# Own homes for the first weights, the convolution's root behind the output projection, and no block choice in the first two chunks

## The edit

It has three parts.

- The first fifteen A tiles each get a buffer of their own: the five B buffers, the four A buffers, three new ones in a stretch of memory that is free at the start, and three tiles borrowed from later work (`MTC1`, `XT0`, `XT1`). Six loads are issued at once, and nine more as the first tokens are normalised. B loads take a B buffer after the A tile in it is done with, and later A loads use the four A buffers in turn.
- The convolution's output goes into the output projection without its root. The root, now one column of 4 values to a partition, is kept; the attention's scale is multiplied by it, and the norm behind the projection cancels it, with epsilon times the mean added to that norm's mean.
- In chunks 0 and 1 importance sums, choice of blocks and the bias from it are left out, and the compressed branch's value product has 65 columns for 128.

```diff
+ALL = 16 * 64 // CH
...
-    between = [(7, (0.8, ("pick", c, 0)))]
+    between = [(7, (0.8, ("pick", c, 0)))] if c >= ALL else []
...
-    between = [(4, (1.5, ("bias", c, 0))), (5, (0.8, ("pick", c, 1))), (0, (1.5, ("bias", c, 1)))]
+    between = [(4, (1.5, ("bias", c, 0))), (5, (0.8, ("pick", c, 1))), (0, (1.5, ("bias", c, 1)))] if c >= ALL else []
...
+FIRST_A = ("WB0", "WB1", "WB2", "WB3", "WB4", "WA0", "WA1", "WA2", "WA3", "WX0", "WX1", "WX2", "MTC1", "XT0", "XT1")
...
-    ahead = {"A": NA, "B": NB}
...
+    home, before_in, last_in, slot_next = {}, {}, {}, {}
+    for name, use in [("A", u) for u in slot_order["A"]] + [("B", u) for u in slot_order["B"]]:
+        i = slot_order[name].index(use) if len(home) < N_A else (len(home) - N_A if name == "A" else len(home) - len(slot_order["A"]))
+        home[use] = FIRST_A[i] if name == "A" and len(home) < N_A else "W%s%d" % (name, i % (NA if name == "A" else NB))
+        before_in[use] = last_in.get(home[use])
+        last_in[home[use]] = use
+        if before_in[use]:
+            slot_next.setdefault(slot_end[before_in[use]], []).append(use)
...
-            for ct in range(4):
-                ins = pe.matmul(ps[:, :], ones[:], YSQ[:, ct, :], start=(ct == 0), stop=(ct == 3))
+            for tt in range(4):
+                for ct in range(4):
+                    ins = pe.matmul(ps[:, tt:tt + 1], YSQ[:, ct, tt * 128:(tt + 1) * 128], mean[:, :], start=(ct == 0), stop=(ct == 3), skip_group_check=True)
...
-        def act_csum(c):
-            act.wait_ge(*ev.at("consts"))
-            act.wait_ge(*ev.at("mm", "ysum", c))
-            act.activation(out=RB[:, :], in_=SC.of("ysum", c)[:, :], func=AF.Sqrt, bias=EPSC, scale=1.0 / 512).then_inc(
-                *ev.up("act_root", "bank_read", "ysum", c))
...
+            if t[0] == "ya":
+                pool.tensor_tensor(SUMS[:, col:col + 1], SUMS[:, col:col + 1], POWER[:, :], ALU.pow).then_inc(*ev.up("pool_mean", "inverse", *t))
+                pool.wait_ge(*ev.at("inverse", *t))
+                pool.wait_ge(*ev.at("root", t[1]))
+                pool.tensor_tensor(RS[:, col:col + 1], SUMS[:, col:col + 1], CR[t[1] % 2][:, t[2]:t[2] + 1], ALU.mult).then_inc(*ev.up("pool_root", "rstd", *t))
...
+        def pool_csum(c):
+            pool.wait_ge(*ev.at("bank_read", "ysum", c))
+            if c > 1:
+                pool.wait_ge(*ev.at("rstd", "out", 0, c - 2, 3))
+            pool.tensor_tensor(CR[c % 2][:, :], CM[c % 2][:, :], HALF[:, :], ALU.pow).then_inc(*ev.up("pool_conv", "root", c))
+            pool.tensor_scalar(CE[c % 2][:, :], CM[c % 2][:, :], EPS, None, ALU.mult).then_inc(*ev.up("pool_conv", "root", c))
...
-            for use in slot_order["A"][:NA]:
+            for use in slot_order["A"][:6]:
                 pool_load(use)
...
+                if stage == "unit" and a[:2] == ["a", 0]:
+                    for use in slot_order["A"][6 + 9 * a[2] // 4:6 + 9 * (a[2] + 1) // 4]:
+                        pool_load(use)
...
-                if stage == "rope" and a == [0, 1]:
-                    for use in slot_order["B"][:NB]:
-                        pool_load(use)
...
+                dve.wait_ge(*ev.at("bank_read", "conv", c, ct, 2))
+                if ct == 0 and c > 1:
+                    dve.wait_ge(*ev.at("mm", "out", 0, c - 2, 3, 1, 3))
+                elif ct == 0 and c == 1:
+                    borrowed(dve, "MTC1")
+                dve.tensor_scalar(MTC[c % 2][:, ct, :], Y[:, ct, :], gcols[:, 32 + ct:33 + ct], None, ALU.mult).then_inc(*ev.up("dve_mixed", "mixed", c, ct))
 
         def dve_csum(c):
-            dve.wait_ge(*ev.at("bank_read", "ysum", c))
-            dve.reciprocal(RB[:, :], RB[:, :]).then_inc(*ev.up("dve_rstd", "conv_rstd", c))
-            dve.wait_ge(*ev.at("conv_rstd", c))
+            dve.wait_ge(*ev.at("mm", "ysum", c))
             if c > 1:
-                dve.wait_ge(*ev.at("mm", "out", 0, c - 2, 3, 1, 3))
-            for ct in range(4):
-                dve.scalar_tensor_tensor(out=MTC[c % 2][:, ct, :], in0=Y[:, ct, :], scalar=gcols[:, 32 + ct:33 + ct], in1=RB[:, :],
-                                         op0=ALU.mult, op1=ALU.mult).then_inc(*ev.up("dve_mixed", "mixed", c, ct))
+                dve.wait_ge(*ev.at("root", c - 2))
+            dve.tensor_scalar(CM[c % 2][:, :], SC.of("ysum", c)[:, 0:4], EPS, None, ALU.add).then_inc(*ev.up("dve_cmean", "bank_read", "ysum", c))
...
-            n = 128 if br == "cmp" else 65
+            n = 128 if br == "cmp" and c >= ALL else 65
...
-            if br == "cmp":
+            if br == "cmp" and c < ALL:
+                dve.tensor_tensor(ya, po3[:, :, 0:64], w4, ALU.mult).then_inc(*ev.up("dve_mix", "bank_read", "o", *t))
+            elif br == "cmp":
```

More of the change, by code:

```diff
@@ L443, in lay_out @@
             slot_end[use] = n
-    ahead = {"A": NA, "B": NB}
[L445 to L450, removed]
+    home, before_in, last_in, slot_next = {}, {}, {}, {}
[6 more added lines that the diff above has]
+            slot_next.setdefault(slot_end[before_in[use]], []).append(use)
+    ring_of = {use: name for name in "AB" for use in slot_order[name]}
     kept = set()
@@ L495, in lay_out @@
         P = ring("P", [sb("P%d" % i, [128, CH], BF16) for i in range(4)])
-        W = {"A": [sb("WA%d" % i, [128, 2048], BF16) for i in range(NA)], "B": [sb("WB%d" % i, [128, 2048], BF16) for i in range(NB)]}
-        SUMS = sb("SUMS", [128, 48], F32); RS = sb("RS", [128, 48], F32); POWER = sb("POWER", [128, 1], F32)
+        W = {"WA%d" % i: sb("WA%d" % i, [128, 2048], BF16)[:, :] for i in range(NA)}
+        W.update({"WB%d" % i: sb("WB%d" % i, [128, 2048], BF16)[:, :] for i in range(NB)})
+        W.update(MTC1=MTC[1][:, :, :].rearrange("p k t -> p (k t)"), XT0=XT[0][:, :].bitcast(BF16), XT1=XT[1][:, :].bitcast(BF16))
+        CM = [sb("CM%d" % i, [128, 4], F32) for i in range(2)]; CR = [sb("CR%d" % i, [128, 4], F32) for i in range(2)]; CE = [sb("CE%d" % i, [128, 4], F32) for i in range(2)]
+        HALF = sb("HALF", [128, 4], F32); SUMS = sb("SUMS", [128, 48], F32); RS = sb("RS", [128, 48], F32); POWER = sb("POWER", [128, 1], F32)
         junk = sb("junk", [128, D], BF16)
@@ L515, in lay_out @@
             YSQ = sb("YSQ", [128, 4, CH], BF16, st_v); XIN = sb("XIN", [128, CH], F32, st_v)
-            TAP = sb("TAP", [128, CH], F32, st_v); RB = XIN
+            TAP = sb("TAP", [128, CH], F32, st_v)
         st_a = ExitStack()
@@ L540, in lay_out @@
                 MM = sb("MM", [128, 2, D], F32, st_m)
+                W.update({"WX%d" % i: sb("WX%d" % i, [128, 2048], BF16, st_m)[:, :] for i in range(3)})
         POST = TH
@@ L552, in w_of @@
         def w_of(*use):
-            name, i = slot_at[use]
-            return W[name][i % ahead[name]]
+            return W[home[use]]
         def front(n):
@@ L689, in pe_score @@
                     pe.wait_ge(*ev.at("moved", c, 0))
-                    if g == 0:
+                    if g == 0 and c >= ALL:
                         pe.wait_ge(*ev.at("bias", c, 0))
-                else:
+                elif c >= ALL:
                     pe.wait_ge(*ev.at("bias", c, g))
@@ L724, in pe_value @@
             if br == "cmp":
-                v, n = VCMP[:, j, g, :], 128
+                n = 128 if c >= ALL else 65
+                v = VCMP[:, j, g, 0:n]
             else:
@@ L870, in act_square @@
                 act.wait_ge(*ev.at("sumsq", *squares[-1]))
-            act.activation(out=junk[:, 0:n], in_=src, func=AF.Square, accum_out=SUMS[:, col:col + 1]).then_inc(
+            act.activation(out=junk[:, 0:n], in_=src, func=AF.Square, scale=(512 if t[0] == "ya" else D) ** -0.5, accum_out=SUMS[:, col:col + 1]).then_inc(
                 *ev.up("act_square", "sumsq", *t))
@@ L1026, in act_xs @@
             act.wait_ge(*ev.at("mm", "xs", c, h, mt))
+            if (c, h, mt) == (0, 0, 0):
+                borrowed(act, "WX0", "WX1", "WX2")
             act.activation(out=PX[2 * h + mt][:, :], in_=B.of("xs", c, h, mt)[:, :], func=AF.Exp, scale=1.0 / 16).then_inc(
@@ L1047, in act_load @@
         def act_load(q, use):
-            name, i = slot_at[use]
-            array, row = slot_source(name, use)
+            array, row = slot_source(ring_of[use], use)
             q.wait_ge(*ev.at("kept", array, row))
             w_ready(q, use)
-            q.dma_start(out=w_of(*use)[:, :], in_=keep_d[array][row]).then_inc(*ev.up("kept_w%s_slot%d" % (name, i % ahead[name]), "w", *use, by=16))
+            q.dma_start(out=w_of(*use), in_=keep_d[array][row]).then_inc(*ev.up("kept_to_" + home[use], "w", *use, by=16))
         def scalar_program():
@@ L1056, in scalar_program @@
                 for use in slot_next.get(n - 2, ()):
-                    if use not in first_load and slot_at[use][0] == "A":
+                    if use not in first_load and ring_of[use] == "A":
                         act_load(act, use)
@@ L1099, in w_ready, with w_given_back @@
         def w_ready(eng, use):
```

(82 more changed lines are left out.)

4 lines of the change are left out of this document (1 added, 3 removed).

## What the kernel has to compute

```python
def rmsnorm(x, g):
    y = xf * lax.rsqrt(jnp.mean(xf * xf, axis=-1, keepdims=True) + EPS)
    return (y * g.astype(jnp.float32)).astype(x.dtype)
...
    z = cg * xin                      # short convolution, 3 taps, 512 channels
    return bg * zc
...
    imp = jnp.einsum("bgrqk,ks->bgqs", p_c, slc_map)
    imp = jnp.where(forced, FORCE, jnp.where(future, -FORCE, imp))
    _, sel = lax.top_k(imp, n_sel)    # 16 blocks of 64 tokens
...
    mixed = jnp.concatenate([rmsnorm(y_conv, norm_conv_out), rmsnorm(y_att, norm_attn_out)], axis=-1)
    h = h + rmsnorm(mixed @ w_out, norm_mix_post)
```

## Baseline

| | |
|---|---|
| measured times | 2815.47 and 2976.42 us |
| profiled execution | 2813.53 us, span 2812.2 us |
| cores | 2800.5 to 2812.2 us, granted clock 0.946 to 0.952 |
| TensorE busy | 2438.9 us (87%) |
| VectorE busy | 1468.0 us (52%) |
| ScalarE busy | 1442.2 us (51%) |
| chain that ended last | PE 66%, DVE 16%, ACT 6%, issue 5%, DMA 5% |

### Profiler output for the unedited kernel

One profiled execution on the slowest core, in us unless ns is written; L12 is line 12 of the kernel. 1 busy time (PEld: TensorE's weight loads), 2 busy tenths in 40 slices (PEclk: granted clock), 3 DMA queues, 4 the chain that ended last, 5 costly groups with the idle time before them and its releaser, 6 DMA issues.

```text
span 2812.2 us, 47375 instructions; the slowest of 8 cores (2800.5 to 2812.2 us)
## 1 busy us (share of the span) xinstructions
PE 2438.9 (87%) x17856; PEld 1278.5 (45%) x17856; DVE 1468.0 (52%) x3376; ACT 1442.2 (51%) x3045; POOL 279.1 (10%) x634
## 2 busy tenths in 40 slices
PE   3567879878999789988999889998899999999797
PEld 2243344434554355535554455544455455553343
DVE  4375475277545764465545655455453553433542
ACT  1153245325652577238852688426885279851311
POOL 2111011110000110000100111001010000101100
PEclk9798999999999899999999999999999999999899
DMA  7955589972437425552445324453234442235343
GB/s 156 210 127 155 147 175 203 213 228 84 123 122 215 119 71 137 179 165 72 117 132 179 123 80 113 130 179 117 79 91 122 143 136 69 76 113 178 107 142 120
DMA packets 185491, 382.90 MB, mean 136 GB/s; under 512 B 90672, under 2 KB 97712, under 8 KB 185264
## 3 DMA queue, kind: packets, MB, share of 16 engines
q1 hardware_dynamic: 157584, 286.99, 33.9%
q0 software_dynamic: 12560, 37.84, 8.7%
q10 hardware_dynamic: 15120, 55.06, 6.3%
HBM read 346.88 MB, written 48.76 MB: 141 GB/s over the span
## 4 chain that ended last, share of the span: by engine, by line
PE 66%; DVE 16%; ACT 6%; issue 5%; DMA 5%; POOL 1%; SPq 1%; DVEq 0%; ACTq 0%; POOLq 0%
PE psb L147 39%; PE pss L147 16%; PE pso L147 9%; ACT P L155 3%; DVE TH L127 2%; ACT junk L155 2%; DMA UT<-UA 1%; DMA WA<-wa 1%; DVE RT L119 1%; DVE UTBF L119 1%; DVE OXA L123 1%; DVE part L119 1%; PE psb L151 1%; DVE H L119 1%; DMA cw_s<-cw 1%
## 5 line engine op out<-in xcount | busy, mean ns | idle before, releaser
L155 ACT ACTIVATE P<-pss 128x512 bf16<-128x512 f32 (+1 forms) x1728 | 879.7, 530 | 357.6 <-PE pss L147 332.4
L147 PE MATMUL psb<-UTBF,WB 128*128 128x512 bf16 (+1 forms) x3392 | 887.1, 382 | 27.3 <-DVE UTBF L119 22.0
L147 PE MATMUL pss<-QS,KE 128*128 128x512 bf16 (+3 forms) x1152 | 422.7, 368 | 35.7 <-ACT P L155 30.4
L147 PEld LDWEIGHTS psb<-UTBF,WB 128*128 128x128 bf16 x3392 | 305.8, 99 | 294.6 <-DVE UTBF L119 24.2
L147 PEld LDWEIGHTS pso<-VV,P 128*128 128x128 bf16 x4224 | 273.4, 99 | 209.5 <-issue 6.9
L147 PE MATMUL psb<-WB,AT 128*128 128x512 bf16 x1408 | 348.3, 381 | 14.0 <-DVE TH L127 6.4
L147 PE MATMUL pso<-VV,P 128*128 128x65 bf16 x4224 | 316.5, 195 | 2.8 <-ACT P L155 2.8
L127 DVE SCALAR_TENSOR_TENSOR TH<-TH,psb 128x512 f32<-128x512 f32 x176 | 120.6, 685 | 286.6 <-ACT TH L155 286.4
L147 PE MATMUL pss<-UT,WA 128*128 128x512 bf16 x640 | 171.0, 416 | 59.9 <-DMA WA<-wa 32.0
L147 PEld LDWEIGHTS psb<-WB,AT 128*128 128x128 bf16 x1408 | 131.7, 98 | 160.9 <-DVE UTBF L115 11.2
L155 ACT ACTIVATE TH<-psb 128x512 f32<-128x512 f32 x176 | 104.8, 596 | 177.4 <-PE psb L147 174.2
(11 more groups left out here) (179 smaller groups left out, 2941.5 us busy)
## 6 DMA issues: line engine op xcount, KB each, us to landing
WB<-keep_b SPq DMA_DIRECT2D x322, 512.0 KB, 3.5
WA<-keep_a ACTq DMA_DIRECT2D x105, 512.0 KB, 4.7
WB<-wb POOLq DMA_DIRECT2D x46, 512.0 KB, 8.6
keep_b<-WB SPq DMA_DIRECT2D x46, 512.0 KB, 8.5
H<-x SPq DMA_DIRECT2D x32, 512.0 KB, 6.6
out<-FO SPq DMA_DIRECT2D x32, 512.0 KB, 3.7
XT<-x SPq DMA_DIRECT2D x28, 512.0 KB, 4.5
gpost<-gpost SPq DMA_DIRECT2D x24, 512.0 KB, 8.2
```

The costliest lines, as they stand in the source:

```text
L147: return self.carry(self.eng.matmul(*a, **k))
L155: return self.carry(self.eng.activation(**k))
```

## A guess before measuring

TensorE was taken to bound the kernel on the whole (87% busy), but weight loads the start of chunk 0. Terms 34 + 6 + 10 + 6 + 8 - 2 = 62 us off 2815.5 gave 2753 us, range 2716 to 2790.

## On the chip

Run time went down by 0.77%.

The changed kernel takes 0.9923 of the time before (95% interval 0.9902 to 0.9945): a median of 2795.4 us beside 2816.4 us, 21 us less. Executions in which the cores of one die ran at a lower clock are left out of every comparison here.

A forecast was written before the change was run, and what follows sets the result against it.

The forecast's parts named there:

- six terms: Start 34, chunk 0 root 6, chunk 0 choice 10, chunk 1 6, chunks 2 to 7 8, dense weights -2 us.
- forecast 34 us: Chunk 0 projections, 53 to 145 us: 32 us of weight waits and 5 us of half-clock matmuls go, 3 us given back.
- The 5 us forecast for faster matmuls: Chunk 0 projections: groups of eight matmuls at half clock (3.57 us) become groups at 1.89 us, 5 us more off.
- strongest risk: Start: nine added early loads crowd out tokens and constants, chunk 0's dense weights become the limit; about 2826 us.
- 3 us off for constants and borrowed tiles: Start: later constants and the borrowed tiles give back 3 us of the gain from earlier loads.
- 2 us for a like loss: First pass over dense weights, DMA at 0.93 between 380 and 600 us: pulled earlier, may not follow in full; 2 us lost.
- 10 us in chunk 0: Chunk 0, VectorE: importance sums and two picks of 3.5 us go, some transposes and bias copies too; 10 us off.
- part of 6 us in chunk 1: Chunk 1, more dense work merged in: shorter root and missing block choice together bring 6 us.
- 6 us in chunk 0: Chunk 0 convolution on VectorE: root's idle, reciprocal and four scalings become four cheaper scalings; 6 us off.
- 8 us later: Chunks 2 to 7, where TensorE has other work: the shorter root brings about 1.3 us each, 8 us.
- The 9.5 us: Chunk 0 convolution's root on VectorE: 3.36 us idle, 3.35 us reciprocal, 2.74 us scalings; basis for 1.3 us per later chunk.

## Afterwards

### Why the forecast was three times too large

Forecast were 62 us, the sum of six terms; measured were 21 us of the slowest core and 27 us of the median core (2808.4 to 2781 us). The points below are timed by the convolution's sum of squares, which TensorE forms once in each chunk; the first sum ends the start.

**The start, forecast 34 us, brought 1.7 us. This is the main cause.** The reading was: TensorE waits 31.96 us for first weights while the DMA engines were at 0.65 before that, so load earlier and the waits go. The waits did go and the gap was filled. The step that failed is that nothing else would wait. The casting loads (which convert float32 through GpSimd's queue) of fifteen tiles, together with the stores of kept copies, filled the DMA engines from the start (share 1.02 to 53 us). The transfers that the next step needs are small and came in the middle of that: the 32 KB moves of keys and values for the compression landed after 24.6 us instead of 5.1. And ScalarE, which in its own order came to a reload for chunk 1, stood 24.93 us until the buffer's store was done. TensorE waited 15.47 + 17.20 us for these two, 32.67 us for 31.96. With ScalarE's reloads moved behind the compression, the second wait was gone and the first sum came 8.7 us earlier; with the loads of the convolution's weights held back until the small moves had landed, the first wait fell to 3.1 us, but the ones behind ScalarE grew, and the sum came at 136.5 us for 134.2. The 5 us forecast for faster matmuls did not come either: behind each of the two waits a group of eight took 3.56 and 3.60 us. The forecast named crowding at the start as its strongest risk, but as crowded tokens and constants and late dense weights; in the sum it took 3 us off for constants and borrowed tiles, and nothing for small moves or for an engine that waits for a store.

With the old rings put back under the two other parts, the first sum came at 134.8 us, the time was 2803.2 us, and the median core 2792.4 us. So the homes, for which the 34 us stood, brought 0.6 us at the start and 8 us of time in all (11 us in the median core), from the stretch behind it. These missing 26 us are most of the 41 us by which the forecast was off.

**It was what stood ahead of what, and not the bytes in all.** With both moves together, ScalarE's reloads behind the compression and the convolution's casting loads behind the small moves, the first sum of squares came at 128.0 us for 134.2, and a third wait appeared: ScalarE stood 34.3 us for moves of 128 KB, of the rotated queries, that took 27.3 us to land. With the kept stores behind these moves as well, and the casting loads of the convolution ahead of any wait for such a store, the moves landed in about 6 us, the sum came at 115.2 us, and the kernel took 2778.2 us, 17 us less than the changed kernel and 38 us less than the one before. The same tiles are loaded and stored in it, and the DMA engines are about as full (0.92 busy to 53 us and 1.03 from there to 100 us); in the first 100 us they moved 18.52 MB, in the changed kernel 19.89 MB, 7% more. What is ahead of the first sum differs in bytes as well as in place: 21.69 MB were moved by then, 28.70 MB in the changed kernel. So it is excluded that the start must pay for all its bytes in any order, but not that the bytes put ahead of the sum count. How the 19 us divide between the stores held back and the loads held back was not separated. And even in this order the first sum came only 20.7 us before that of the kernel before, not 34.

The Trainium skill, page "DMA: Bandwidth & Descriptors", section "Issuing engines are not separate DMA queues", says that transfers started from different engines end up on the same 16 DMA engines and interleave. The trace agrees: a 32 KB move on SyncE's queue took 24.6 us beside GpSimd's casting loads, 9.5 us with six of these loads held back, and 5.1 to 5.9 us in the kernel before and where the stores were held back too.

**A start that is gained is not all kept.** Of the 19.0 us that the best order gained up to the first sum, 11.0 were left at the second, 7.7 at the third, 12 us in the median core's span. The forecast took 2 us for a like loss. The loads and stores that were moved out of the way have to be done in the next stretch; that they are what costs there is likely, but was not tested. The last step, stores held back and loads ahead of them, put the first sum from 128.0 to 115.2 us, and nothing of that is left at the third (609.7 and 609.5 us). That its time is lower still by 12.7 us is in large part a slowest core nearer to the median (9 us above it, not 16), in three executions beside two, and may be luck.

**No choice in the first two chunks: right in the stretch and in the median core, not in the time.** Forecast were 10 us in chunk 0 and part of 6 us in chunk 1. With this part alone the stretch from the first to the second sum took 201.6 us for 212.7, and the median core 12 us less, but the slowest core 2812.9 us for 2816.4. That stretch is not full on TensorE (75.50 us busy of 105 us after 145 us in the kernel before), so that what VectorE no longer does can come off.

**The root behind the projection: sized too large.** Forecast were 6 us in chunk 0, part of 6 us in chunk 1 and 8 us later. With the root added to the missing choice, old rings under both, the stretch between the first two sums did not shorten (202.3 us for 201.6), and the median core gained 4 us (2796.6 to 2792.4). From the third sum to the eighth it gained 3.0 us, 0.6 us a chunk where 1.3 were forecast. The 9.5 us that it was to take away in a chunk were read from VectorE's own rows, a wait among them, and count the four scalings, of which 0.49 us each stay in the changed kernel; that a wait of TensorE hung on all this was assumed.

**The slowest core is not the typical one.** Before, the slowest core is 8 us over the median (2816.4 and 2808.4 us); in the changed kernel 14 us (2795.4 and 2781). In its profiled execution the slowest has a granted clock of 0.949 and the fastest, 24 us shorter, 0.955. So 6 of the 27 us gained in the median core don't show in the time, and with the missing choice alone 8 of 12. What sets a core's clock was not found.

### What to carry to other kernels

A gap in the DMA strip can be filled only with what is not in front of something small and urgent. Before loads are pulled forward, list the small moves and the engines that wait in their own order for a store in the same stretch, and issue stores and far prefetches behind them. And of a gain at the start, follow one point in each stage through both traces to see how much of it reaches the end.

### What the runs showed that was not expected

- A 32 KB move took 24.6 us to land beside the casting loads, a 128 KB move 27.3 us beside kept stores and loads (12.4 us in the kernel before). With the stores held back, and the loads late, it was 5.9 and 3.1 us; with the stores held back and the loads early, the DMA engines full from 53 to 100 us (1.03), still 5.8 and 6.3 us.
- A wait in the order of an engine that only issues a transfer cost as much as one for data: ScalarE stood 24.93 us for a store whose reload nobody needed before chunk 1, and TensorE 17.20 us behind it. With the stores held back as well as ScalarE's reloads and the convolution's loads, GpSimd stood 54.25 us for one store, ahead of loads that TensorE then waited 23.52 us for.
- A stall of TensorE was followed by slow matmuls: in the kernel with the best order the group of eight at 80.46 us took 1.89 us (2.4 GHz), and the one at 93.22 us, right after the stall of 10.04 us, 3.62 us (1.2 GHz). So that stall cost its own length and 1.7 us more. The mean granted clock between 53 and 100 us was 0.60 in the changed kernel and 0.78 in this one.
